# Three experts in the first step of a mixture stage, and a new order of its weight tiles

### What does this kernel compute?

```python
D_EXPERT = D_MODEL // 2
EXPERT_TOPK = 2
...
g_val, g_idx = lax.top_k(g_prob, 1)
...
e_val, e_idx = lax.top_k(e_logits, EXPERT_TOPK)
...
for g in range(G):
    hg = jax.nn.silu(jnp.einsum('td,edf->tef', t, w_gate[g])) * jnp.einsum('td,edf->tef', t, w_up[g])
    y = y + jnp.einsum('tef,efd->td', hg * combine[:, g, :, None], w_down[g])
```

### What does the change do?

Step 0 now holds expert 0 in 64 columns and experts 1 and 2 in 32 each. Step 1 holds expert 3 in 64 and the expert of rank 3 in 64. So expert 1 goes from 64 columns to 32 and expert 3 from 32 to 64. Nine tiles belong to step 0 in place of six, and six to step 1 in place of nine. The slots ahead of the routing stay the same in number and are filled with other rows: the spare area of 1536 columns holds the start of expert 3's up tile, where it held the start of a down tile. Slots 5, 6 and 7 are read for the last time in step 0, so the tiles of step 2 are issued at points of step 0 rather than of step 1. VectorE builds the first one-hot from one block of 64 and two of 32.

```diff
-FIXED_ROWS = ((0, 0, 64), (0, 64, 64), (1, 0, 32), (1, 32, 32))
+FIXED_ROWS = ((0, 0, 64), (0, 64, 32), (0, 96, 32), (1, 0, 64))
...
+            cols = slice(SPARE, 3 * TILE // 4)
+            sp.dma_start(expert_slot(TABLES)[:, cols], A["w_expert"][l, 10, :, cols]).then_inc(moe_half[l][TABLES], 16)
             read_by(1, 0)
             quarter(0, of_expert(a, 0), 3, moe_w[l][0])
             quarter(3, of_expert(a, 1), 3, moe_w[l][3])
+            quarter(TABLES, A["w_expert"][l, 10, :, :], 3, moe_w[l][TABLES])
...
             sp.wait_ge(moe[l]["four_read"], 5)
             half(1, of_expert(a, 2), 0, moe_first[l])
-            sp.dma_start(expert_slot(4)[:, SPARE:TILE // 2], A["w_expert"][l, 11, :, SPARE:TILE // 2]).then_inc(moe_first[l], 16)
+            b = ranked(0)
+            half(5, of_expert(b, 0), 0, moe_first[l])
             read_by(1, 1)
-            half(1, A["w_expert"][l, 8, :, :], 1, moe_w[l][1])
-            half(4, A["w_expert"][l, 11, :, :], 1, moe_w[l][4])
-            b = ranked(0)
+            half(1, of_expert(a, 2), 1, moe_w[l][1])
+            half(5, of_expert(b, 0), 1, moe_w[l][5])
             sp.wait_ge(moe[l]["four_read"], 6)
-            half(5, of_expert(b, 0), 0, moe_first[l])
-            read_by(1, 2)
-            half(2, of_expert(a, 2), 1, moe_w[l][2])
-            half(5, of_expert(b, 0), 1, moe_w[l][5])
-            sp.wait_ge(moe[l]["four_read"], 7)
             half(6, of_expert(b, 1), 0, moe_w[l][6])
             half(7, of_expert(b, 2), 0, moe_w[l][7])
-            read_by(2, 0)
+            read_by(1, 2)
+            half(2, A["w_expert"][l, 11, :, :], 1, moe_w[l][2])
             half(6, of_expert(b, 1), 1, moe_w[l][6])
             half(7, of_expert(b, 2), 1, moe_w[l][7])
             four = [ranked(r) for r in range(6, 10)]
+            read_by(2, 0)
             load_ranked(0, four[0], 0)
+            load_ranked_pieces(four[2], 0)
             read_by(2, 1)
             load_ranked(8, four[1], 0)
-            load_ranked_pieces(four[2], 0)
             load_ranked(3, four[3], 0)
+            load_ranked(4, four[1], 1)
             read_by(2, 2)
             load_ranked(1, four[0], 1)
-            load_ranked(4, four[1], 1)
             load_ranked(2, four[2], 1)
...
-            SMALL = ((0, 32, 0), (32, 64, 1), (64, 96, 2), (96, P, 2))
+            SMALL = ((0, 32, 0), (32, 64, 0), (64, 96, 1), (96, P, 2))
...
-            step(0, HALVES, ((0, 1), (3, 1)), ((1, 1), (4, 1)), ((2, 1), (5, 1)), first=True)
-            step(1, SMALL, ((6, 1), (7, 1), (0, 2)), ((8, 1), (9, 1), (3, 2)), ((1, 2), (4, 2), (2, 2)), split=True)
+            step(0, SMALL, ((0, 1), (3, 1), (8, 1)), ((1, 1), (4, 1), (5, 1)), ((2, 1), (6, 1), (7, 1)), first=True)
+            step(1, HALVES, ((9, 1), (0, 2)), ((8, 2), (3, 2)), ((2, 2), (1, 2)), split=True)
```

More of the change, by code:

```diff
@@ L801, in program @@
     SPARE = 1536
-    spare_down = area(SPARE)
+    spare_up = area(SPARE, 3, 512)
     mdoh_at = pos[0]
@@ L817, in program @@
     gpw = area(4, 2, 2)
-    chosen = area(4, 2, 2)
+    chosen = area(6, 2, 3)
     w128 = area(4, 2, 2)
@@ L935, in program @@
     moe_w = [[sem(f"moe{l}_w{s}") for s in range(SLOTS + 4)] for l in range(2)]
-    moe_half = [{s: sem(f"moe{l}_half{s}") for s in (0, 3)} for l in range(2)]
+    moe_half = [{s: sem(f"moe{l}_half{s}") for s in (0, 3, TABLES)} for l in range(2)]
     moe_second = [[sem(f"moe{l}_{w}_second") for w in ("up", "down")] for l in range(2)]
@@ L1048, in load_tables @@
         def load_tables(cols):
-            sp.dma_start(expert_slot(TABLES)[:, cols], A["w_expert"][1, 7, :, cols]).then_inc(moe_w[1][TABLES], 16)
+            sp.dma_start(expert_slot(TABLES)[:, cols], A["w_expert"][1, 6, :, cols]).then_inc(moe_w[1][TABLES], 16)
         def load_experts(l):
@@ L1075, in load_behind_parts @@
                     for s in (DENSE_SLOTS, DENSE_SLOTS + 1):
-                        sp.dma_start(expert_slot(s)[:, cols], A["w_expert"][l, s, :, cols]).then_inc(
+                        row = {4: 4, 5: 7}[s]
+                        sp.dma_start(expert_slot(s)[:, cols], A["w_expert"][l, row, :, cols]).then_inc(
                             moe_ahead[l] if c < segment_end[l] - 1 else moe_w[l][s], 16)
@@ L1088, in load_first_down @@
                              ).then_inc(moe_ahead[l], 16)
-                sp.dma_start(spare_down, A["w_expert"][l, 11, :, 0:SPARE]).then_inc(moe_first[l], 16)
+                sp.dma_start(spare_up, A["w_expert"][l, 10, :, 0:SPARE].rearrange("p (k n) -> p k n", k=3)
+                             ).then_inc(moe_ahead[l], 16)
             for s in ((6, TABLES, 0, 7, 1, 2, 3, 4), (0, 3, 7, TABLES, 1, 2, 4, 6))[l]:
@@ L1096, in load_experts @@
                     sp.dma_start(expert_slot(s)[:, high], A["w_expert"][l, 2, :, high]).then_inc(moe_w[l][s], 16)
-                    sp.dma_start(expert_slot(s)[:, low], A["w_expert"][l, 8, :, low]).then_inc(moe_ahead[l], 16)
+                    sp.dma_start(expert_slot(s)[:, low], A["w_expert"][l, 11, :, low]).then_inc(moe_ahead[l], 16)
                 elif s == DENSE_SLOTS:
@@ L1104, in load_experts @@
                     sp.wait_ge(gate_scaled, 8)
-                    load_tile(s, 7)
-                    load_pieces(l, A["w_expert"][l, 10, :, :], PIECES[0:1])
+                    load_tile(s, 6)
+                    load_pieces(l, A["w_expert"][l, 9, :, :], PIECES[0:1])
                 elif s == TABLES:
@@ L1111, in load_experts @@
                     take_slot(s)
-                    load_tile(s, {6: 6, 7: 9}.get(s, s))
+                    load_tile(s, {6: 5, 7: 8}.get(s, s))
             sp.wait_ge(moe[l]["kept"], 1)
-            load_pieces(l, A["w_expert"][l, 10, :, :], PIECES[1:2])
+            load_pieces(l, A["w_expert"][l, 9, :, :], PIECES[1:2])
             def load_ranked_pieces(e, w):
@@ L1172, in load_experts @@
             sp.wait_ge(psum_full, uses["slotw", l]["full"])
-            load_pieces(l, A["w_expert"][l, 10, :, :], PIECES[2:3])
+            load_pieces(l, A["w_expert"][l, 9, :, :], PIECES[2:3])
             sp.wait_ge(moe[l]["four_read"], 5)
             half(1, of_expert(a, 2), 0, moe_first[l])
-            sp.dma_start(expert_slot(4)[:, SPARE:TILE // 2], A["w_expert"][l, 11, :, SPARE:TILE // 2]).then_inc(moe_first[l], 16)
+            b = ranked(0)
+            half(5, of_expert(b, 0), 0, moe_first[l])
             read_by(1, 1)
-            half(1, A["w_expert"][l, 8, :, :], 1, moe_w[l][1])
-            half(4, A["w_expert"][l, 11, :, :], 1, moe_w[l][4])
-            b = ranked(0)
+            half(1, of_expert(a, 2), 1, moe_w[l][1])
+            half(5, of_expert(b, 0), 1, moe_w[l][5])
             sp.wait_ge(moe[l]["four_read"], 6)
-            half(5, of_expert(b, 0), 0, moe_first[l])
-            read_by(1, 2)
-            half(2, of_expert(a, 2), 1, moe_w[l][2])
-            half(5, of_expert(b, 0), 1, moe_w[l][5])
-            sp.wait_ge(moe[l]["four_read"], 7)
             half(6, of_expert(b, 1), 0, moe_w[l][6])
             half(7, of_expert(b, 2), 0, moe_w[l][7])
-            read_by(2, 0)
+            read_by(1, 2)
+            half(2, A["w_expert"][l, 11, :, :], 1, moe_w[l][2])
             half(6, of_expert(b, 1), 1, moe_w[l][6])
@@ L1278, in _ @@
                 load_tables(slice(0, OLD_TABLES))
-                load_pieces(1, A["w_expert"][1, 10, :, :], PIECES[0:1])
+                load_pieces(1, A["w_expert"][1, 9, :, :], PIECES[0:1])
             if key == ("ret_out", 3):
@@ L2024, in first_downs, with second_ups @@
                 return first_down[:, k, cols] if s == 2 and k < 2 else chunk(s, per, k, cols)
[L2026 to L2031, removed]
+            def second_ups(s, per, k, cols):
+                return spare_up[:, k, cols] if s == TABLES and k < 3 else chunk(s, per, k, cols)
             def spread_over(ranges, w, per, bank, x_, k, cols, start, stop, tile_of=chunk):
@@ L2064, in step @@
                 for g, tiles in enumerate((gates, ups)):
+                    tile_of = second_ups if split and g == 1 else chunk
                     for s, loads in tiles:
@@ L2069, in step @@
                             pe.wait_ge(moe_half[l][s], 64)
+                        if split and s == TABLES:
+                            pe.wait_ge(moe_half[l][s], 16)
                     if first and g == 1:
-                        pe.wait_ge(moe_ahead[l], 128)
+                        pe.wait_ge(moe_ahead[l], 144)
                     w = [s for s, _ in tiles]
@@ L2082, in step @@
                             pe.wait_ge(moe_second[l][0], parts * 32)
-                        mm = spread_over(ranges, w, 8, g, xe, k, slice(0, 512), k == 0, k == KC - 1)
-                        if first and k in ((0, 1, 3, 5), (3,))[g] or split and g == 0 and k == 3:
+                        mm = spread_over(ranges, w, 8, g, xe, k, slice(0, 512), k == 0, k == KC - 1, tile_of)
+                        if first and k in ((0, 1, 3, 5), (3,))[g]:
```

(29 more changed lines are left out.)

### Where does the old version spend its time?

How to read it: one execution, slowest core, us unless ns; L and a number is a source line. 1 busy time by engine, 2 the same in 40 slices (tenths; PEclk the granted TensorE clock), 3 DMA queues, 4 the chain that set the end, 5 groups by cost and what they waited for, 6 DMA issues and landing times.

```text
span 1387.6 us, 25050 instructions
## 1 busy us (share of the span) xinstructions
PE 1341.9 (97%) x9911; PEld 1056.6 (76%) x9911; DVE 802.2 (58%) x1465; ACT 563.8 (41%) x971; POOL 159.8 (12%) x158
## 2 busy tenths in 40 slices
PE   7999999999999999999999999997999999998897
PEld 7777999999868999999889995443448778454343
DVE  6968777677876766678766856111118766311112
ACT  4566554445666444546434633111116353111111
POOL 3000163333001431321000010000000001000000
PEclk9999999999999999999999999999999999999999
DMA  9141644445404545453543779999998259999995
GB/s 363 79 183 62 235 174 177 182 181 188 175 4 163 196 182 198 182 199 144 200 159 122 273 317 386 386 429 425 420 422 358 109 216 412 399 420 428 423 420 230
DMA packets 42855, 354.50 MB, mean 255 GB/s; under 512 B 4662, under 2 KB 10166, under 8 KB 18176
## 3 DMA queue, kind: packets, MB, share of 16 engines
q1 hardware_dynamic: 40688, 347.77, 62.8%
q0 software_dynamic: 1056, 4.44, 0.9%
q10 hardware_dynamic: 1008, 0.85, 0.2%
HBM read 351.95 MB, written 1.09 MB: 254 GB/s over the span
## 4 chain that ended last, share of the span: by engine, by line
PE 85%; DMA 7%; DVE 4%; ACT 1%; issue 1%; POOL 1%; SPq 0%; DVEq 0%; ACTq 0%; POOLq 0%
PE psum L2036 17%; PE psum L1406 15%; PE psum L1408 14%; PE psum L1407 14%; DMA ring<-w_expert_dram 7%; PE psum L2012 3%; PE psum L1444 2%; PE psum L1479 2%; PE psum L1995 1%; PE psum L1870 1%; PE psum L1869 1%; PE psum L1871 1%; DVE weight_low L2821 1%; PE psum L1794 1%; PE psum L1784 1%
## 5 line engine op out<-in xcount | busy, mean ns | idle before, releaser
L1406 PE MATMUL psum<-x_high,weight_low 128*128 128x256 f32 (+1 forms) x1096 | 317.9, 290 | 2.8 <-DVE arena L2867 1.4
L1407 PE MATMUL psum<-x_low,weight_high 128*128 128x256 f32 (+1 forms) x1096 | 311.3, 284 | 0.0
L1408 PE MATMUL psum<-x_high,weight_high 128*128 128x256 f32 (+1 forms) x1096 | 310.5, 283 | 0.0
L2821 DVE TENSOR_TENSOR weight_low<-ring,weight_high 128x1024 fp32r<-128x1024 f32 x196 | 247.1, 1274 | 78.9 <-ACT weight_high L2295 78.3
L2295 ACT ACTIVATE weight_high<-ring 128x1024 fp32r<-128x1024 f32 x196 | 204.7, 1055 | 127.7 <-PE psum L1408 99.6
L1406 PEld LDWEIGHTS psum<-x_high,weight_low 128*128 128x128 f32 x1096 | 205.9, 188 | 11.0 <-issue 3.6
L1408 PEld LDWEIGHTS psum<-x_high,weight_high 128*128 128x128 f32 x1096 | 206.8, 189 | 0.0
L1407 PEld LDWEIGHTS psum<-x_low,weight_high 128*128 128x128 f32 x1096 | 206.3, 188 | 0.6
L2036 PE MATMUL psum<-ring,xn 128*32 128x512 f32 (+2 forms) x800 | 144.7, 613 | 5.4 <-DMA ring<-w_expert_dram 5.4
L1406 PE MATMUL psum<-hidden_high,weight_low 128*128 128x272 f32 (+1 forms) x512 | 145.9, 285 | 0.2 <-DVE hidden_low L3024 0.2
L1408 PE MATMUL psum<-hidden_high,weight_high 128*128 128x272 f32 (+1 forms) x512 | 145.9, 285 | 0.0
(11 more groups left out here) (432 smaller groups left out, 2446.7 us busy)
## 6 DMA issues: line engine op xcount, KB each, us to landing
ring<-w_dense_dram SPq DMA_DIRECT2D x66, 2048.0 KB, 7.8
ring<-w_expert_dram SPq DMA_DIRECT2D x30, 2048.0 KB, 21.1
ring<-w_expert_dram SPq DMA_DIRECT2D x48, 1024.0 KB, 16.2
ring<-w_expert_dram SPq DMA_DIRECT2D x28, 512.0 KB, 9.1
arena<-w_expert_dram SPq DMA_DIRECT2D x14, 1024.0 KB, 18.0
ahead_a<-w_expert_dram SPq DMA_DIRECT2D x12, 1024.0 KB, 18.1
constants_sb<-w_expert_dram SPq DMA_DIRECT2D x5, 2048.0 KB, 14.7
ahead_a<-w_expert_dram SPq DMA_DIRECT2D x4, 2048.0 KB, 18.5
```

Of the source, the lines that this page charges most:

```text
L1406: pe.matmul(o, wl[:, c % 4, cols], high, start=start, stop=False)
L1407: pe.matmul(o, wh[:, c % 4, cols], low, start=False, stop=False)
L1408: return pe.matmul(o, wh[:, c % 4, cols], high, start=False, stop=stop)
L2821: v.tensor_tensor(split_view(wl, (name, j), c), quarter_view((name, j), q), split_view(wh, (name, j), c).bitcast(F32), ALU.subtract).then_ ...
```

### What were the times without the change?

| | before |
|---|---|
| time, median of 3 runs | 1389.18 us (1388.91 to 1391.75) |
| profiled execution, its time / its span | 1389.47 us / 1387.6 us |
| TensorE busy | 1341.9 us (97%) |
| VectorE busy | 802.2 us (58%) |
| read from HBM | 351.95 MB |
| chain that ended last | PE 85%, DMA 7%, DVE 4% |

### Faster or slower?

Slower: a run takes 2.0% more time than it did.

The changed kernel takes 1417.78 us (median, 1414.97 to 1418.55) against 1389.53 us for the kernel before: the ratio is 1.0200, with a 95% interval of 1.0188 to 1.0212. It is slower by about 28 us.

A forecast was written before the change was run, and what follows sets the result against it. The prediction took weight transfers to bound the mixture stages; filling queue holes of 3.2 and 1.5 us, 4.6 together, gave 1389.2 - 4.6 = 1384.6 us. Range 1380 to 1415 us, to reach an extra step's 1413.9.

The forecast's parts named there:

- that expert 1 would fit: First one-hot's room for expert 1, cut from 64 columns to 32: likeliest forecast assumed no extra step; no row told the counts.
- the case without an extra step: Both mixture stages stay bound by transfers and the whole 4.6 us gain reaches the end: 1384.6 us; chance of faster 0.55.
- The other side: Expert 1 over 32 tokens in one layer: six more tiles, 12.6 MB, cost 29.3 us, giving 1413.9 us; chance of slower 0.30.
- the better order of loads: From the middle of step 0, two to four more half tiles may be issued, filling queue holes worth 4.6 us.
- The holes of the queue: Queue at 344 to 378 GB/s during steps 0 and 1, against 429 full: 3.2 us first stage, 1.5 us second.
- Transfers, not TensorE, bound the stage: Inside a mixture stage TensorE looks full, but the stage ends when its bytes have landed.
- 29.9 and 18.7 us on the chain: Taken as TensorE's chain waiting for expert tiles, at 940.9 in the first stage and 1352.2 in the second.
- That swapping shapes is free for TensorE: Steps 0 and 1 exchange shapes; a pass takes 7.0 us over two or four ranges, so TensorE loses nothing.

### Why was the prediction wrong, and where it was right?

**The main cause.** Expert 1, cut from 64 columns to 32, has more than 32 tokens in the first mixture stage. Its rest goes to one extra step (gate, up and down once more, for two experts), which loads six more tiles, 12.58 MB, in a stage whose end is set by its transfers; that costs 29.2 us (27.3 to 31.3). With that one room cut and nothing else, the kernel before went from 1390.59 to 1419.31 us, a ratio of 1.0210 (1.0196 to 1.0225), and its main queue from 347.77 to 360.35 MB. With experts 1 and 3 exchanged, so that expert 1 keeps 64 columns, the same change took 1386.57 us, a ratio of 0.9973 (0.9963 to 0.9982).

**The step that failed: that expert 1 would fit.** The prediction took the case without an extra step as the likeliest, 1384.6 us, and gave slower 0.30. It had read rightly that no extra step ran before. But that says of expert 1 only that it has at most 64 tokens; the 32 that it gets now was bounded by no row, and the forecast sum had no term for it. The counts follow from the inputs and the router, not from the kernel, so what was needed was to count the tokens of each expert before its room was cut.

**The other side was named, with a sound price, but its sum came out short.** The prediction said that more than 32 tokens would cost 29.3 us and give 1413.9 us, and closed its range at 1415. The price was right: 29.2 us with the room cut alone. But the sum took off a gain of 4.6 us from the better order of loads, and less than that arrived beside the extra step: between the room cut alone and the whole change the ratios (1.0210 and 1.0200) differ by 0.0010, 1.4 us, and the intervals overlap. In the traces, too, the better order takes 2.8 us off the two stages beside the extra step, from the start of step 0 to the last landing (225.7 us against 227.6, and 196.2 against 197.1). Against the kernel before, the trace of the changed kernel starts step 0 of the first stage 0.5 us later (843.77 us against 843.30), takes 2.7 us less from there to the landing that step 4 waits for (124.9 us against 127.6), and 30.1 us more from that landing to the last of the stage (100.8 against 70.7). These add up to 27.9 us, the amount by which the last landing moved, from 1041.5 to 1069.5. The upper end of the range left no margin for any of this.

**The holes of the queue: right in kind.** The prediction said that earlier issue would fill stretches of 344 to 378 GB/s while steps 0 and 1 run. It did: the first 70 us of the first stage moved 412 GB/s in place of 388, those of the second 419 in place of 409. In the variant without an extra step (experts 1 and 3 exchanged), putting the issue points of steps 1 and 2 back and nothing else brought a stretch of 338 GB/s back, and the gain was gone (1391.13 us against 1386.57). That the gain hangs on the issue points is shown; that the holes alone carry it is not, as the traces, one of each, place only 1.8 of these 4.6 us inside the two stages.

**Its size: roughly right where no extra step ran, though uncertain.** The forecast of 4.6 us lies inside what the exchange of experts 1 and 3 gave, 3.8 us (2.5 to 5.1). The trace of that run accounts for 2.9 us of it between the start of step 0 and the last landing: 196.0 against 198.2 us in the first stage, where 3.2 us were forecast, and 196.1 against 196.8 in the second, where 1.5 were. The spans differ by 2.8 us. The prediction priced the holes against 429 GB/s, one of the fullest slices, while the filled ones move 420 to 424, so 4.6 was somewhat high. Where the gain lies between 2.8 and 3.8 us can't be told from one trace of each; TensorE's mean granted clock, 0.992 with the experts exchanged and 0.990 in the kernel before (medians of the runs), may have a part in it.

**Transfers, not TensorE, bound the stage: right, on a weaker reading than it seemed.** The prediction took 29.9 and 18.7 us on the chain for waits of TensorE. They are single transfers from issue to landing: in the first TensorE was busy for 20.9 us, in the second for all but 0.3 us. TensorE stands at 97% busy and one of its steps takes 27 us, nearly the price of the extra bytes, so the two could be mistaken for each other. What settles it is a run in which TensorE had less to do: half of the gate and up work taken from the steps of the run-time loop, the extra step among them, about 14 us in the first stage (four half passes of 3.5 us), left the changed kernel at 1415.48 us against 1417.78, while TensorE's waits in that stage rose from 10.3 to 19.9 us. The Trainium skill, "DMA: Bandwidth & Descriptors", section "Specifications", states a fabric ceiling of 435 GB/s. The trace comes close to it: from 860 to 1080 us, in slices of 10 us, the changed kernel moved 415 to 434 GB/s (one such slice of another run reads 439). No slice lies far below the fullest, so there was no spare rate to carry six more tiles.

**That swapping shapes is free for TensorE: right.** In both kernels the passes over one, two and four ranges take 7.0 us; the 70 us after the start of step 0 show 70.0 us busy in both.

### What carries over to other kernels?

Where a kernel gives data a fixed room and a slower path takes what is beyond it, a change of the rooms is first a question about the data: count it, for each layer, before a single row of the profile is weighed. In a stage that is bound by transfers, price the slower path by its bytes at the rate of the full queue, and a better order only by the holes that it fills; here one overflow cost about eight times what the order gave. Look for the holes where TensorE is fully busy: they lay far ahead of the waits that they lengthened.

### What did the runs show of the hardware that was not expected?

TensorE's clock fell behind a wait for tiles, and the next matmuls paid for it. In the changed kernel TensorE waited 2.4 us, up to 949.1, ahead of the down of step 3. The stretches show the granted clock, the third number from the end, go from 1.00 to 0.50, the lower of its two levels (1.2 of 2.4 GHz), and back:

```profile
946.00:948.00 2.00, 0.72 (x7) 0.52 (x5) 1.21 (x4) 0.60 (x1) 0.00 (x0) 1.00 1.04 442
...
950.00:952.00 2.00, 2.00 (x16) 0.64 (x12) 0.00 (x0) 0.00 (x0) 0.00 (x0) 0.50 0.94 388
...
954.00:956.00 2.00, 2.00 (x24) 0.63 (x20) 0.00 (x0) 0.00 (x0) 0.00 (x0) 1.00 1.04 433
```

The timeline shows a matmul after the wait at 1.06 us, and the same kind of matmul 3 us later at 0.59 us (start us, duration us, what).

```profile
949.91 1.06 PE L2035 MATMUL psum<-ahead_a,arena 128*32 128x512 f32 x1
...
952.94 0.59 PE L2035 MATMUL psum<-ahead_a,arena 128*32 128x512 f32 x1
```

With half of the gate and up work gone from the steps of the run-time loop, and longer waits, the granted clock of 940 to 1070 us fell from 0.97 to 0.93, and the 14 us of work that were taken out came back as only 9.4 us less busy time. The Trainium skill, "TensorE: Matmul & The Clock Gate", part 1 on the clock gate, says that an idle array runs at 1.2 GHz and a busy one at 2.4; the two durations, and a granted clock under 1 in stretches with waits, agree. Inside the stage it cost nothing that was seen in the time, as the bytes ended the stage. Between the stages it can cost: in the run with the issue points put back, 10 us at a granted clock of 0.83 go with a second stage that began 1.0 us later, counted from the last landing of the first; what made the clock fall there is not shown.
